# Reordering the work of ScalarE, VectorE and GpSimd around the latent attention of a two-block transformer kernel

### What does this kernel compute?

```python
def even_mixer(...):                 # shortened, one stream shown
    q, k, v, r, lr, cq, ckv, kr = split(h @ w_in)
    # GLA: decay gates from lr, both directions; output normed and gated
    o = gla(q, k, v, decays(lr))
    yg = rmsnorm(o, norm_g) * silu(r)
    # MLA: q and k/v from normed latents; the rope part of q is rotated
    qn, qr = split(rmsnorm(cq, q_norm_g) @ w_uq)
    kn, v = split(rmsnorm(ckv, kv_norm_g) @ w_ukv)
    s = (qn @ kn.T + rope(qr) @ rope(kr).T) * 192 ** -0.5
    ym = softmax(s) @ v
    return concat([yg, ym]) @ w_out
```

### What does the change do?

Six edits are made together. (1) `NEXT` now holds chunk e_r[0], so its rounding moves from the step of `uqn` to that of `uqr`. (2) On ACT and DVE the GLA item behind `uqr` (level 8) comes after the rotation of the q tiles and the copies of their context half, not before. (3) The item `gnorms 0` moves from step 3 of MLA to the last place ahead of MLA, and levels 13 and 14 each move one place later, into MLA. (4) The rounding of eout[0], the first chunk of the output projection, moves from step 12 of MLA to ahead of the eviction of the KN tiles. (5) The eviction of four KN tiles, all on ACT before, is shared: 0 and 2 on ACT, 1 and 3 on DVE. (6) The Silu of the four gate tiles (GR), done in two pairs with a table change before and after each pair, is done in one place between level 12 and the eviction of the MV tiles, with one pair of table changes. The amount of arithmetic and of DMA stays as it was, as does the order of the DMAs.

```diff
--- before.py
+++ after.py
@@ -374,7 +374,7 @@
     LAST = "f21"
     AFTER = {"f10": CH["e_lr"][0], "mix0": CH["f20_gu"][1], "f20": CH["f11_gu"][1], "f11": CH["n_q"][0], "mix1": CH["f21_gu"][1]}
     SECOND = set(AFTER.values())
-    NEXT = [j for j in range(CH["e_c"][1], CH["eout"][1] + 1) if j != CH["e_r"][0]]
+    NEXT = range(CH["e_c"][1], CH["eout"][1] + 1)
 
     def splits_at(i):
 
@@ -485,12 +485,10 @@
         return SMOOTH[n - 2] if n >= 2 else None
 
 
-    gla_items = [("level", i) for i in range(10)] + [("gouts", 0)] + [("level", i) for i in range(10, 14)]
+    gla_items = [("level", i) for i in range(10)] + [("gouts", 0)] + [("level", i) for i in range(10, 13)] + [("gnorms", 0)]
     GLA_FIRST = len(gla_items)
-    gla_items += [("level", 14), ("gnorms", 0)] + [("level", i) for i in range(15, 20)] + [("gouts", 1), ("gnorms", 1)]
+    gla_items += [("level", i) for i in range(13, 20)] + [("gouts", 1), ("gnorms", 1)]
     work3 = spread(gla_items[GLA_FIRST:], 16)
-    work3[12].append(("split", CH["ukv"][0]))
-    work3[14].insert(0, ("gates", 1))
     GATES = [(0, 0), (1, 0), (0, 1), (1, 1)]
 
     units4 = []
@@ -1394,14 +1392,6 @@
                     e.wait_ge(*at(x))
                 e.copy(GO[g % 2], ps["go", g]).then_inc(*up("a_evict", ("gox", g)))
                 e.activation([SUM, SQ][g % 2], ps["go", g], ACT.Square).then_inc(*up("square", ("gsq", g), ("gn", g)))
-        elif what == "gates":
-            act_silus(e)
-            for c in (2 * h, 2 * h + 1):
-                e.wait_ge(*at(("gr", c)))
-                e.activation(GR[:, c, :], GR[:, c, :], ACT.Silu).then_inc(*up("silu", ("grs", c)))
-            act_logs(e)
-        elif what == "split":
-            act_splits(e, h)
         elif what == "gnorms":
             act_roots(e, *[(("g", g), P, g % 2, [("gt", g - 2)] if h else [("qr", g % 2)]) for g in (2 * h, 2 * h + 1)])
 
@@ -1467,21 +1457,25 @@
             act_evict(e, QN[:, j, :], ("qn", j)).then_inc(*up("a_evict", ("qn", j)))
         some(1)
         act_splits(e, CH["uqr"][0])
-        some(1)
         for j in range(2):
             e.wait_ge(*at(("qrrot", j)))
             e.copy(QR[:, j, con], ps["qr", j][:, con]).then_inc(*up("a_evict", ("qrc", j)))
+        some(1)
         for j in range(2):
             act_splits(e, CH["e_r"][j])
             some(1)
-            if j:
-                act_gla(e, "gates", 0)
             for c in (2 * j, 2 * j + 1):
                 act_evict(e, GR[:, c, :], ("gr", c)).then_inc(*up("a_evict", ("gr", c)))
             some(1)
-        for j in range(4):
+        act_splits(e, CH["ukv"][0])
+        for j in (0, 2):
             act_evict(e, KN[:, j, :], ("kn", j)).then_inc(*up("a_evict", ("kn", j)))
         some(1)
+        act_silus(e)
+        for c in range(4):
+            e.wait_ge(*at(("gr", c)))
+            e.activation(GR[:, c, :], GR[:, c, :], ACT.Silu).then_inc(*up("silu", ("grs", c)))
+        act_logs(e)
         for t in range(4):
             act_evict(e, MV[:, t, :], ("mv", t)).then_inc(*up("a_evict", ("mv", t)))
         some(1)
@@ -2066,8 +2060,6 @@
                     e.copy_predicated(dst, mask.bitcast(U32), src).then_inc(*up("d_own", ("own", h, x)))
             if h + 2 < len(GLA):
                 dve_decays(e, h + 2)
-        elif what == "split":
-            dve_splits(e, h)
         elif what == "gnorms":
             for g in (2 * h, 2 * h + 1):
                 e.wait_ge(*at(("root", ("g", g))))
@@ -2144,12 +2136,15 @@
             dve_evict(e, QN[:, j, :], ("qn", j))
         some(1)
         dve_splits(e, CH["uqr"][0])
-        some(1)
         for j in range(2):
             dve_rotate(e, QR[:, j, :], P, ps["qr", j], ("qr", j), STAT[j][:, 0:S], STAT[j][:, S:T2], ("qrrot", j), ("qr", j))
+        some(1)
         for j in range(2):
             dve_splits(e, CH["e_r"][j])
             some(2)
+        dve_splits(e, CH["ukv"][0])
+        for j in (1, 3):
+            dve_evict(e, KN[:, j, :], ("kn", j))
         some(2)
 
         def end(e, hr, b):
@@ -2336,8 +2331,6 @@
     def pool_gla(e, what, h):
         if what == "level" and h + 1 < len(GLA):
             pool_decays(e, h + 1)
-        elif what == "split":
-            pool_splits(e, h)
 
     def pool_even(e):
         gi = [x for x in gla_items[:GLA_FIRST]]
@@ -2365,6 +2358,7 @@
         for j in range(2):
             pool_splits(e, CH["e_r"][j])
             some(2)
+        pool_splits(e, CH["ukv"][0])
         some(2)
         for items in work3:
             for what, h in items:
```

### What did one profiled run look like?

How to read it: one execution, slowest core, us unless ns; L and a number is a source line. 1 busy time by engine, 2 the same in 40 slices (tenths; PEclk the granted TensorE clock), 3 DMA queues, 4 the chain that set the end, 5 groups by cost and what they waited for, 6 DMA issues and landing times. The chain is left out here.

```text
span 2223.6 us, 32077 instructions
## 1 busy us (share of the span) xinstructions
PE 2190.4 (99%) x12630; PEld 1866.5 (84%) x12630; DVE 1445.8 (65%) x2180; ACT 945.5 (43%) x1561; POOL 668.0 (30%) x319
## 2 busy tenths in 40 slices
PE   9999999999999999999999999999999999989999
PEld 8998999998888877867788888788888878878887
DVE  5655454478888577776777765687665474348656
ACT  5664465543222245455532223352222255455443
POOL 4433345422222223322122322212222223213443
PEclk9999999999999999999999999999999999999999
DMA  8456545554554322211333533334554262114553
GB/s 308 153 200 230 198 163 199 171 203 171 197 208 170 108 92 79 86 39 38 129 146 145 196 142 112 126 132 150 191 190 155 100 148 92 68 56 152 171 204 118
DMA packets 79572, 329.85 MB, mean 148 GB/s; under 512 B 19088, under 2 KB 29456, under 8 KB 55872
## 3 DMA queue, kind: packets, MB, share of 16 engines
q1 hardware_dynamic: 79424, 327.81, 41.5%
HBM read 326.70 MB, written 1.08 MB: 147 GB/s over the span
## 5 line engine op out<-in xcount | busy, mean ns | idle before, releaser
L2290 POOL TENSOR_TENSOR WL<-WF,WH 128x1024 fp32r<-128x1024 f32 (+1 forms) x247 | 577.7, 2340 | 1380.3 <-ACT WH L1106 1380.0
L530 PE MATMUL ps<-H,WL 128*128 128x256 f32 (+1 forms) x2472 | 629.7, 337 | 1.9 <-DVE WL L1622 1.4
L1106 ACT CAST WH<-WF 128x1024 fp32r<-128x1024 f32 (+3 forms) x506 | 461.9, 956 | 256.2 <-PE ps L538 167.3
L538 PE MATMUL ps<-H,WH 128*128 128x512 f32 (+1 forms) x2120 | 561.2, 346 | 0.1
L559 PE MATMUL ps<-H,WH 128*128 128x512 f32 (+1 forms) x1968 | 529.7, 348 | 4.7 <-ACT H L1235 2.0
L530 PEld LDWEIGHTS ps<-H,WL 128*128 128x128 f32 x2472 | 437.6, 190 | 67.4 <-issue 2.6
L538 PEld LDWEIGHTS ps<-H,WH 128*128 128x128 f32 x2120 | 372.6, 190 | 49.5 <-DVE H L1633 0.3
L1701 DVE CUSTOM_DVE_ANT_0 TMP<-AR 128x1024 f32<-128x1024 f32 x216 | 412.9, 1950 | 0.9
L559 PEld LDWEIGHTS ps<-H,WH 128*128 128x128 f32 x1968 | 345.3, 190 | 56.0 <-issue 9.1
L1622 DVE TENSOR_TENSOR WL<-WF,WH 128x1024 fp32r<-128x1024 f32 (+2 forms) x260 | 316.2, 1216 | 110.5 <-ACT WH L1106 109.2
L530 PE MATMUL ps<-HID,WL 128*128 128x512 f32 (+1 forms) x880 | 304.8, 346 | 0.0
(11 more groups left out here) (265 smaller groups left out, 2377.9 us busy)
## 6 DMA issues: line engine op xcount, KB each, us to landing
WF<-in_w SPq DMA_DIRECT2D x170, 1024.0 KB, 4.8
AR<-in_ada SPq DMA_DIRECT2D x120, 512.0 KB, 5.7
WF<-in_w SPq DMA_DIRECT2D x80, 704.0 KB, 4.1
AR<-in_piece SPq DMA_DIRECT2D x12, 1024.0 KB, 7.8
AR<-bias_rows SPq DMA_DIRECT2D x12, 256.0 KB, 7.3
AR<-in_rpb SPq DMA_DIRECT2D x12, 256.0 KB, 6.6
AR<-in_cond SPq DMA_DIRECT2D x2, 1024.0 KB, 6.9
X<-in_x SPq DMA_DIRECT2D x2, 512.0 KB, 4.2
```

The costliest lines, as they stand in the source:

```text
L530: return e.matmul(b[:, 0:S] if both else b, l, hi, start=first, stop=False, skip_group_check=both)
L538: return e.matmul(b, h, lo, start=False, stop=end)
L1106: e.copy(h[:, k0:k1, :], src[:, k0:k1, :]).then_inc(*up("w_hi", ("hi", i, q)))
L2290: e.tensor_tensor(l[:, k0:k1, :], src[:, k0:k1, :], h[:, k0:k1, :].bitcast(F32), ALU.subtract).then_inc(*up("p_lo", ("lo", i, q)))
```

### How long did it take before?

| quantity | value |
|---|---|
| time, median of 3 | 2222.28 us (2221.66 to 2225.35) |
| profiled execution, its own time | 2225.35 us |
| its span | 2223.6 us |
| TensorE (PE) busy | 2190.4 us, 99% |
| VectorE (DVE) busy | 1445.8 us, 65% |
| ScalarE (ACT) busy | 945.5 us, 43% |
| GpSimd (POOL) busy | 668.0 us, 30% |
| PE busy in 960 to 980, 980 to 1000, 1000 to 1020 us | 18.17, 19.57, 19.00 of 20 us |
| DVE busy in the same three | 16.46, 18.70, 15.28 of 20 us |
| mean of one rounding of half a chunk on ACT (L1106) | 0.956 us |
| ACT, two Ln of norm statistics (L1369) and two Exp (L1372), at 977.59 us | 1.26 and 1.15 us |
| DVE, gating of two normed tiles (L2075, L2080), at 979.39 us | 1.41 and 1.28 us |

### Faster or slower?

Change in run time: +0.58%.

The changed kernel takes 2237.43 us in the median of six executions (2232.36 to 2240.32), the kernel before 2222.11 us beside it: slower by 15.3 us. The ratio is 1.0058 with a 95% interval of 1.0047 to 1.0068. It isn't that of the two medians (1.0069), as more executions were compared for it (15 of the changed kernel, again 2232.36 to 2240.32); of 2222 us it is 12.9 us. The profiled execution took 2238.59 us, its span is 2236.8 us, 13.2 us above the span before.

The account below looks back on a forecast made before the run. TensorE, busy 99% of the span, was taken to bound the kernel. New idle of 2 us at level 9 plus 3.3 at the start of MLA, less 0.3, gave 5 us: 2227.3 us, range 2223 to 2231.

Parts of the forecast that it names:

- The forecast of slower: Whole kernel: new TensorE idle time at level 9 and the start of MLA, 2227.3 us; chance of slower 0.60.
- the start of the latent attention: Start of MLA: first maximum near 975.5 instead of 970.63 us behind ScalarE's added work; net about 3.3 us of idle.
- only its idle time can move: TensorE, whole span: busy 99%, its own work stays the same, so only added or removed waits change the time.
- just in time: Level 9: the later rounding of e_r[0] should just be in time; no time was charged for it.
- Level 9's 2 us: Before level 9: exponential behind both rotated tiles' copies, q operand at about 933.7 us against 931.64; about 2 us new idle.
- the wait for the KN copies: Start of MLA: a short TensorE wait for VectorE's KN evictions, counted inside the 3.3 us.
- The give-back of 0.3 us: End of MLA: second table pair and VectorE's part of the rounding leave, where TensorE hardly waited; 0.3 us gained.
- the opposite case of the forecast: MLA: lighter ScalarE load and rounding taken out remove most of 3.3 us TensorE idle, about 2219.5 us; chance of faster 0.04.

### Why the time rose, and by more than was forecast

**Main cause.** The change put weight roundings and table changes ahead of short chains that TensorE waits for, and TensorE idled 8.1 us more in the even mixer (11.3 against 3.3 us). Behind this idle time its clock fell to the lower level and the same matmuls took 4.9 us longer (93.24 against 88.30 us). Together that is the 13.0 us by which the mixer's stretch, from level 8 to the last GLA outputs inside the attention, grew (91.57 to 104.57 us), and the two spans differ by 13.2 us. The measured ratio of 1.0058 stands for 12.9 us. The medians of six differ by 15.3 us; the profiled execution of the kernel before was its slowest (2225.35 against a median of 2222.11), that of the changed kernel lay 1.2 us above its own.

**The forecast of slower, from the start of the latent attention and from level 9, was right in direction.** It was 2227.3 us, with 2231 as the upper end. It named a wait of 2 us before level 9, the step of the gated linear attention that follows the rotation, and 3.3 us at the start of the latent attention, less 0.3 us: 5 us in all. Waits measured: 3.3 us at level 9 and the chunk around it (2.66 and 0.64), and 4.8 us from there on. With these 8.1 us alone the time would have been about 2230.4 us; the slow matmuls carry it past 2231.

**The step that failed: "only its idle time can move", with matmuls taken at the duration they had before.** Idle time has a second price. Level 9's sixteen matmuls took 3.60 us instead of 2.00 after a wait of 2.66 us, with the mean granted clock at 0.83 and 0.74 in 932 to 940 us (0.50 within); from 984 to 992 us it was 0.73 and then 0.50. With nine matmuls of no use put into the idle time and nothing else changed, the clock stayed at 1.00 and the stretch fell from 104.57 to 100.83 us, though TensorE did more. This is the largest term that was missing. It agrees with the Trainium skill, "TensorE: Matmul & The Clock Gate", Part 1, which says that the default state is throttled and activity releases the throttle.

The stretch of every profiled kernel, split into TensorE's idle time and the time that it took for the same work (for the filled kernel less the 8.6 us that the rows of the added matmuls take):

| kernel | stretch, us | idle, us | same work, us |
|---|---|---|---|
| before | 91.57 | 3.3 | 88.3 |
| before, only level 8 behind the rotation | 92.71 | 4.4 | 88.3 |
| changed | 104.57 | 11.3 | 93.2 |
| changed, idle time filled | 100.83 | 4.1, and 8.6 filled | 88.2 |
| changed, output projection's rounding back | 100.60 | 9.2 | 91.4 |
| changed, all KN tiles on ScalarE | 107.87 | 8.5 | 99.3 |
| changed, gnorms 0 back in the attention | 104.40 | 9.2 | 95.2 |
| changed, gates' Silu apart | 104.34 | 9.8 | 94.6 |

The price isn't steady. All five kernels with long unfilled waits paid it, between 3.1 and 11.0 us; but with the output projection's rounding put back, the same wait of 2.66 us before level 9 was followed by matmuls at full speed (2.00 us). This also shows that it isn't the late operands that make them slow. The six timed executions of the changed kernel spread over 8 us, those of the kernel with its idle time filled, four of them, over 0.6. In the median the filling isn't seen to help: 2236.22 us, ratio 1.0052 against 1.0058, with intervals that overlap.

**The second miss: the moved roundings were charged on ScalarE and VectorE's own time, and the later rounding of e_r[0], the first chunk of the gate weights, was said to be "just in time".** They also hold VectorE up through GpSimd. Twice in the changed kernel, ahead of something that TensorE waits for, a subtraction of 0.42 us took 2.6 us, beside a GpSimd subtraction of 2.5 us. At 922.5 us it delayed the rotation and, with VectorE's own half of the rounding, went into the wait before level 9 of 2.66 us plus 0.64 us for the low part of the chunk; with only the order of rotation and level 8 changed the wait was 1.13 us. At 965.6 us it delayed the copies of the KN tiles (the keys of the latent attention) out of their PSUM banks and, through VectorE's decays, ScalarE's next exponential; with that rounding back inside the attention, the subtraction took 0.41 us and the first maximum came 2.18 us earlier. The Trainium skill, "SBUF — State Buffer", in "SBUF: two separate sides", says that a VectorE operation with two SBUF inputs and a GpSimd operation that reads SBUF share a port pair, which the one that starts first holds for its whole instruction; the traces agree, as GpSimd had started first and the VectorE operation each time ended 0.3 us behind GpSimd's. The kernel before had such a row as well (2.62 us at 914.57 us beside a GpSimd operation of 2.67 us), where nothing waited for it.

**Level 9's 2 us came near by two errors that partly cancel.** The forecast left the second rotated tile's copy where it had been, ending at 930.9 us. With level 8 out of its way it ends at 929.46 us, 0.9 us earlier when counted from the start of level 8 (924.37 instead of 924.88 us), so the order alone costs 1.13 us and not 2; the later rounding, counted as nothing, then moves it by 2.45 us.

**The start of the latent attention: right chain, size short.** The forecast had the first maximum 4.9 us later, behind rounding, table loads, Silu, the copies of the value tiles (MV) and the norms of the first pair of GLA heads (gnorms 0). From the last gate copy to that maximum it went from 14.08 to 19.74 us, 5.7 later. That these are near is in part luck: 1.9 us of the forecast were ScalarE's rounding, which cost this chain nothing (without it ScalarE waits for VectorE), and the 2.2 us of contention were not in it. Single causes in this chain don't add. With the gates' Silu apart again it is 1.1 us earlier, as the MV products then wait for the bank of a KN tile; with gnorms 0 moved back it is 0.1 us, as level 13's exponential takes its place; with all KN tiles on ScalarE nothing, the wait of 3.07 us only moves to the next two instructions. The forecast held the wait for the KN copies to be short; it was long and yet didn't set the start.

**The give-back of 0.3 us at the end of the attention** isn't seen, nor is the opposite case of the forecast, in which ScalarE's lighter load removes TensorE's idle time there: the waits are 0.42, 1.00 and 0.5 us against 0.43, 1.00 and 0.4 us.

What stays open: how the 8.1 us divide among the edits exactly, as they overlap; what the later rounding of e_r[0] costs alone, which no run has; and whether moving gnorms 0 alone or the gates alone changes the total, whose ratios of 1.0042 and 1.0038 have intervals that overlap that of the whole change (1.0058).

### What carries over to other kernels?

Where TensorE is busy 99% of the time, price each new wait with the clock too: look whether the granted clock falls behind idle stretches of this size, and give a range that holds both cases. Before moving work between GpSimd and a stretch where VectorE feeds TensorE, look in the trace for VectorE rows of one shape with two durations; the long one beside a GpSimd row is a price that the move brings along. And a long wait isn't by itself what costs: follow the chain to the next fixed point before undoing it.

### What did the runs show of the hardware?

- A VectorE subtraction of 128x256 from SBUF took 0.42 us alone and 2.6 us beside a GpSimd subtraction of 128x1024 (2.5 us), ending about 0.3 us after it.
- With waits of 0.64 and 2.66 us in short succession ahead of them, sixteen matmuls took 3.60 us in the changed kernel, most of it at a clock of 1.2 GHz, and 2.00 us with the output projection's rounding put back. In the three other kernels with such waits and nothing put into them they took 3.79, 2.68 and 3.78 us.
- Nine fp32 matmuls of 128x512 without use, put into waits, made the stretch 3.7 us shorter, and the four timed executions lay within 0.6 us of each other.
